# A two-layer decoder trunk: the seven-product combinations of the FFN output weights, formed by accumulating loads into the weight ring instead of on VectorE through a scratch tensor

## The chip, the cores and the metric

One core of a Trainium2 chip. The metric is the device time of one execution in microseconds. The kernel before was run three times; the median is given with the lowest and the highest. One further execution was profiled; all rows below are of that one.

## The reference

Two layers of a decoder on x of 512 rows by 1024 columns, float32. Layer 0 mixes by RetNet retention (4 heads) and MoBA block attention (4 heads), layer 1 by forgetting attention (8 heads). Each mixer is followed by a dense SwiGLU FFN, and each sub-layer is x + RMSNorm(f(RMSNorm(x))). What the change touches is the second matmul of the FFN:

```python
def swiglu(h, w_in, w_out):
    gu = h @ w_in
    g, u = jnp.split(gu, [FFN_HIDDEN], axis=-1)
    return (jax.nn.silu(g) * u) @ w_out
```

## The kernel before, in words

All weights stream through one ring of 8 slots of 128 x 1024 float32 (512 KB), `w_raw`, in the order in which PE uses them, 240 chunks numbered from 0. SyncE loads chunk c when chunk c-8 has been used (L351 to L364). ScalarE copies it to `w_hi` in the rounded matmul type (`high`, L513), then the difference `w_lo` is formed in place over `w_raw`: by GpSimd (`low`, L387) for most chunks, by VectorE (L1051) for products 1 to 5 of the FFN's output. A float32 product is three matmuls: high times high, low times high, high times low (`exact`, L1321).

Each engine's program is one in-order queue. Stages in order: projections of layer 0 (chunks 0 to 27: values, eight rotated queries and keys, eight plain ones, gate, values), attention, output projection, FFN input (44 chunks), FFN output (42 chunks), and the same again for layer 1.

The FFN's output is a 2 x 2 block product in the seven-product form (Strassen-Winograd). Sides A11, A12, A21, A22 are halves of the hidden activations, weights W11, W12, W21, W22 are blocks of the output matrix of 11 x 512 columns for each of the 128 partitions. Four sums of either kind are needed:

- Left sides: VectorE forms them in `sides` (L1012), then ScalarE and VectorE split them into high and low (`split`).
- Right sides: four combinations of the W blocks, called T1 to T4, are made by `fold` (L1003). There are 11 folds a layer, 22 in all. Fold g takes a 512-column strip of all four blocks, 1 MB, loaded by SyncE into one of two `stage` buffers (L372), runs four subtractions on VectorE in place, and SyncE stores the result, 1 MB, into the DRAM scratch `fold_t` (L375). Folds 0 to 6 are spread over the projections of layer 0, folds 7 to 14 over the FFN input of layer 0, 15 to 21 over that of layer 1. `fold_moves` places their loads and stores between SyncE's weight loads; a stage load waits until the store of the same buffer has landed (L371).
- FFN output, product n of 7: six chunks each, five of 1024 columns and one of 512. `PRODUCTS` (L92) says for each whether its weight comes from `fold_w`, the plain blocks, or from `fold_t`.

```python
PRODUCTS = ((False, W11), (True, T2), (True, T1), (True, T3), (False, W22), (True, T4), (False, W21))
```

The results of products are joined in PSUM by accumulation and by ten `merge` operations a layer on VectorE (L1065).

Also on the way: ScalarE issues at L744 a DMA that writes `bias_rows`, a row of 640 elements for each of 4 heads broadcast to 128 copies, 1.3 MB, to DRAM, and at L748 its skewed re-read into `rel`.

Lines that the prediction's steps touch: L351 to L375 (SyncE's loop), L387 (`low`), L391, L513 to L517 (`high`), L744, L1003 to L1019 (`fold`, `sides`), L1055 (VectorE's low part), L1065 (`merge`), L1136 (the last operation of a rotated query or key), L1323 to L1325 (the three matmuls of `exact`), L1482 (`product`).

Of the kernel before, what the change touches and what calls it, by code (L numbers as in the profile page):

```python
# [30 lines left out]
F32 = mybir.dt.float32  # L31
F32R = mybir.dt.float32r
BF16 = mybir.dt.bfloat16
ALU = mybir.AluOpType
# [3 lines left out]
P = 128  # L38
# [6 lines left out]
FH = FT // 2  # L45
# [17 lines left out]
RING = 8  # L63
# [26 lines left out]
T1, T3, T4, T2 = range(4)  # L90

PRODUCTS = ((False, W11), (True, T2), (True, T1), (True, T3), (False, W22), (True, T4), (False, W21))  # L92
PIECES = ((0, 4), (4, 8), (8, FH))

FOLDS = 11
FOLD_FROM = (0, 7, 15, 22)
FOLD_BASE = (0, FIN0, FIN1)
FOLD_EVERY = (6, 5, 5)


def fold_phase(g):

    return sum(g >= f for f in FOLD_FROM[1:])


def fold_used(g, store):

    phase = fold_phase(g)
    return FOLD_BASE[phase] + 1 + FOLD_EVERY[phase] * (g - FOLD_FROM[phase]) // 2 + (4 if store else 0)


def fold_moves(c):

    used = c + 1 - RING
    return ([(g, True) for g in range(2 * FOLDS) if fold_used(g, True) == used]
            + [(g, False) for g in range(2 * FOLDS) if fold_used(g, False) == used])


def folds_until(g, side):

    return sum(i % 2 == side for i in range(g))

# [21 lines left out]

def lows_by_pool(c):

    return sum(not on_vector(i) for i in range(c + 1))
# [7 lines left out]
def build(nc, x_in, weights, fold_w, gate_rows, norms, gn_gain, rel_bias, forget_bias, ident_in, mask_in, decay_in,  # L155
# [5 lines left out]
    fold_t = nc.dram_tensor("fold_t", [2, 4, P, FH * SEQ], F32, kind="Internal")  # L161

    with ExitStack() as ctx:
# [10 lines left out]
        def arena(name, shape, kib, dt=F32):  # L174
# [32 lines left out]
        stages = [[arena(f"stage_{phase}_{side}", [P, 4, SEQ], at + 8 * side) for side in range(2)]  # L207
                  for phase, at in enumerate((40, 66, 66))]
# [38 lines left out]
        raw_landed = [sem(f"raw_landed{i}") for i in range(RING)]  # L247
        hi_done, lo_done, chunk_used = sem("hi_done"), sem("lo_done"), sem("chunk_used")
# [35 lines left out]
        fold_landed = [sem(f"fold_landed{side}") for side in range(2)]  # L284
        fold_stored = [sem(f"fold_stored{side}") for side in range(2)]
        folded, vec_lo = sem("folded"), sem("vec_lo")
# [50 lines left out]
        @block.sync  # L337
        def _(sp):
            sp.dma_start(x[:, 0], x_tiles[0]).then_inc(x_landed[0], 16)
            sp.dma_start(x[:, 1], x_tiles[1]).then_inc(x_landed[1], 16)  # L340
            sp.dma_start(gain_pre[:], norms[0, 0].partition_broadcast(P)).then_inc(gain_pre_landed, 16)
            sp.dma_start(w_raw[:, 0], weights[0]).then_inc(raw_landed[0], 16)
            sp.dma_start(onehot[0:BUCKETS + 1, :], onehot_in).then_inc(rel_in_landed, 16)
            sp.dma_start(rel_table[0:BUCKETS + 1, :], rel_bias).then_inc(rel_in_landed, 16)
            sp.dma_start(w_raw[:, 1], weights[1]).then_inc(raw_landed[1], 16)
            sp.dma_start(x[:, 2], x_tiles[2]).then_inc(x_landed[2], 16)
            sp.dma_start(w_raw[:, 2], weights[2]).then_inc(raw_landed[2], 16)
            sp.dma_start(x[:, 3], x_tiles[3]).then_inc(x_landed[3], 16)
            sp.dma_start(w_raw[:, 3], weights[3]).then_inc(raw_landed[3], 16)
            sp.dma_start(rotary[:], rotary_in).then_inc(rotary_landed, 16)  # L350
            for c in range(AHEAD, N_CHUNKS):  # L351
                if c >= RING:
                    sp.wait_ge(chunk_used, c + 1 - RING)
                at = fout(c)
                if at is None:
                    source = weights[c if c < FOUT0 else c - 42]
                else:
                    layer, n, i = at
                    folded_t, which = PRODUCTS[n]
                    if folded_t:  # L360
                        sp.wait_ge(fold_stored[0], 16 * folds_until(FOLDS * (layer + 1), 0))
                        sp.wait_ge(fold_stored[1], 16 * folds_until(FOLDS * (layer + 1), 1))
                    source = (fold_t.ap() if folded_t else fold_w)[layer, which][:, i * CHUNK:i * CHUNK + width(c)]
                sp.dma_start(w_raw[:, c % RING, 0:width(c)], source).then_inc(raw_landed[c % RING], 16)  # L364
                for g, store in fold_moves(c):
                    layer, side = g // FOLDS, g % 2
                    part, held = slice(g % FOLDS * SEQ, (g % FOLDS + 1) * SEQ), stages[fold_phase(g)][side][:]
                    if not store:

                        if g >= 2:  # L370
                            sp.wait_ge(fold_stored[side], 16 * folds_until(g, side))  # L371
                        sp.dma_start(held, fold_w[layer].rearrange("b p k -> p b k")[:, :, part]).then_inc(fold_landed[side], 16)  # L372
# [11 lines left out]
        def _(pool):  # L384
            steps = [0]

            def low(c, group=0):  # L387

                n = width(c)
                pool.wait_ge(hi_done, group * RING + (c + 1))  # L390
                nc.gpsimd.tensor_tensor(w_lo[:, c % RING, 0:n], w_raw[:, c % RING, 0:n],  # L391
                                        w_hi[:, c % RING, 0:n].bitcast(F32), ALU.subtract).then_inc(lo_done, 1)

# [100 lines left out]
            lows(FOUT0 + 36, V1)  # L494
# [5 lines left out]
            lows(FOUT1 + 36, N_CHUNKS)  # L500
# [4 lines left out]
        def _(act):  # L505
# [245 lines left out]
            act.wait_ge(fold_stored[1], 16 * folds_until(FOLD_FROM[1], 1))  # L751
# [13 lines left out]
            def copy_moba_v(t):  # L765
                if t == 0:
                    act.wait_ge(fold_stored[0], 16 * folds_until(FOLD_FROM[1], 0))
# [103 lines left out]
        def _(vec):  # L871
# [131 lines left out]
            def fold(g):  # L1003

                w11, w12, w21, w22 = (stages[fold_phase(g)][g % 2][:, i, :] for i in range(4))
                vec.wait_ge(fold_landed[g % 2], 16 * folds_until(g + 1, g % 2))
                own(nc.vector.tensor_tensor(w11, w12, w11, ALU.subtract))
                own(nc.vector.tensor_tensor(w12, w22, w12, ALU.subtract))
                own(nc.vector.tensor_tensor(w22, w22, w11, ALU.subtract))
                nc.vector.tensor_tensor(w21, w21, w22, ALU.subtract).then_inc(folded, 1)  # L1010

            def sides(p):  # L1012
# [3 lines left out]
                nc.vector.tensor_tensor(s1, a21, a22, ALU.add)  # L1016
                own(nc.vector.tensor_tensor(a21, a11, a21, ALU.subtract))  # L1017
                own(nc.vector.tensor_tensor(a11, s1, a11, ALU.subtract))
                nc.vector.tensor_tensor(s4, a12, a11, ALU.subtract).then_inc(sides_done, 1)  # L1019

            def ffn(layer):

                tile0 = FT * layer
                for p in range(FT):
                    if p == FH:

                        for side in range(2):
                            vec.wait_ge(fold_stored[side], 16 * folds_until(FOLD_FROM[layer + 2], side))
# [4 lines left out]
                    if p < FH:  # L1033
# [3 lines left out]
                        for g in range(FOLD_FROM[layer + 1], FOLD_FROM[layer + 2]):  # L1037
                            if 2 * p + 1 <= fold_used(g, False) + 2 - FINS[layer] <= 2 * p + 2:
                                fold(g)
# [7 lines left out]
            def ffn_out(layer):  # L1047
# [17 lines left out]
                def merge(to, bank, held):  # L1065
                    nc.vector.tensor_tensor(to, ps[:, bank, :], held, ALU.add).then_inc(merged, 1)
# [14 lines left out]
                for t in range(2):  # L1081
                    vec.wait_ge(chunk_used, c0 + 18)
                    vec.wait_ge(merged, 10 * layer + t + 1)
                    merge(work[:, 2 + t, :], 5 + 2 * t, work[:, t, :])
# [4 lines left out]
                for t in range(2):  # L1089
                    vec.wait_ge(chunk_used, c0 + 24)  # L1090
                    vec.wait_ge(merged, 10 * layer + 2 + t + 1)
                    merge(ps[:, 1 + 2 * t, :], 2 * t, work[:, 2 + t, :])
                low(30, 36)
                half_scale(b, (0, 1))
                for t in range(2):
                    vec.wait_ge(chunk_used, c0 + 30)
                    merge(ps[:, 5 + 2 * t, :], 5 + 2 * t, work[:, t, :])
                half_scale(b, (2, 3))
                for t in range(2):
                    vec.wait_ge(chunk_used, c0 + 36)  # L1100
                    merge(ps[:, 2 * t, :], 2 * t, work[:, t, :])
# [20 lines left out]
            fold(0)  # L1122
            vec.wait_ge(rotary_landed, 16)
            for i in range(2 * RET):
# [12 lines left out]
                if i % 3 == 2:  # L1137
                    fold(i // 3 + 1)
            for i in range(2 * MOBA):
                vec.wait_ge(chunk_used, QK0 + 2 * RET + i + 1)  # L1140
                evacuate(moba_qk[:, i, :], 2 * (i % 4) + 1, SCALE if i < MOBA else None)
                if i % 3 == 0:
                    fold(i // 3 + 3)
            fold(6)
# [756 lines left out]
```

## Time and profile before

| | |
|---|---|
| median of 3 runs | 1195.18 us (1194.8 to 1196.22) |
| profiled execution, its own time | 1195.71 us |
| span of that execution | 1193.9 us |
| mean granted TensorE clock | 0.992 of full speed |
| DMA moved | 187.31 MB |

The span is from the first to the last instruction of the profile; some 1.8 us of the execution's own time lie around it. PE is the matmul unit, PEld its weight loads, DVE is VectorE, ACT ScalarE, POOL GpSimd, SP SyncE; a q behind an engine's name marks its DMA-issuing queue. Matmuls are pipelined, so the duration of one (about 0.39 us) is longer than the distance to the next. An idle time of an engine that isn't the bound costs nothing.

### The profile page before, as it was taken

Reading aid. Unit: us, or ns where it says so; the run is one execution under the profiler, and the core shown is the slowest. Engines: PE = TensorE matmul, PEld = TensorE weight load, DVE = VectorE, ACT = ScalarE, POOL = GpSimd, SP = SyncE. Lnnn points to the kernel's source line nnn. Section 1 sums busy time; section 2 is a strip of 40 time slices with the busy share of each in tenths; the row PEclk is TensorE's granted clock in tenths of the full one; section 3 lists DMA queues with packets and bytes.
Section 4 is the critical chain, followed back from the end, with each engine's and each line's share of the span. In section 5 each row is a group of like instructions: output and inputs, shape, how many; then the busy total and the mean of one; then the engine's idle time right before and its main releaser. Section 6 shows DMA issues by size and latency. Waiting matters only on the chain.

```text
span 1193.9 us, 13835 instructions
## 1 busy us (share of the span) xinstructions
PE 1167.4 (98%) x5434; PEld 965.6 (81%) x5434; DVE 670.9 (56%) x823; ACT 447.7 (37%) x681; POOL 477.8 (40%) x268
## 2 busy tenths in 40 slices
PE   8986999999999999999999999999999999999998
PEld 6874888789888888888888888778988888888886
DVE  3725526443757456566654854753474726556673
ACT  5202235544223222266454332553433222225642
POOL 4605644255554444400187443014554444441004
PEclk9997999999999999999999999999999999999999
DMA  7637931216677423256674234111667533235663
GB/s 272 224 66 235 354 116 56 84 56 229 229 246 260 144 88 103 82 169 193 194 290 142 89 101 165 36 36 53 207 238 242 200 134 97 96 94 151 192 195 118
DMA packets 63647, 187.31 MB, mean 157 GB/s; under 512 B 5059, under 2 KB 5315, under 8 KB 63340
## 3 DMA queue, kind: packets, MB, share of 16 engines
q1 hardware_dynamic: 59320, 173.38, 43.8%
q10 hardware_dynamic: 4276, 13.26, 3.9%
q8 instruction: 31, 0.51, 0.2%
q14 instruction: 20, 0.16, 0.0%
HBM read 160.13 MB, written 26.49 MB: 156 GB/s over the span
## 4 chain that ended last, share of the span: by engine, by line
PE 92%; DMA 5%; DVE 1%; POOL 0%; ACT 0%; SPq 0%; issue 0%; DVEq 0%; POOLq 0%
PE ps L1323 28%; PE ps L1324 28%; PE ps L1325 28%; DMA fold_t<-stage 3%; PE ps L1588 2%; PE ps L1554 2%; DMA stage<-fold_w 2%; PE ps L1572 1%; PE ps L1360 1%; DMA w_raw<-weights 1%; PE ps L1690 0%; PE ps L1668 0%; DVE stage L1010 0%; PE ps L1552 0%; PE ps L1693 0%; PE ps L1680 0%
## 5 line engine op out<-in xcount | busy, mean ns | idle before, releaser
L391 POOL TENSOR_TENSOR w_lo<-w_raw,w_hi 128x1024 fp32r<-128x1024 f32 (+1 forms) x179 | 436.2, 2447 | 630.9 <-ACT w_hi L517 628.8
L1323 PE MATMUL ps<-h_hi,w_hi 128*128 128x512 f32 (+1 forms) x1008 | 385.6, 383 | 14.9 <-DVE ret_qk L1136 8.9
L1324 PE MATMUL ps<-h_lo,w_hi 128*128 128x512 f32 (+1 forms) x1008 | 383.7, 381 | 0.0
L1325 PE MATMUL ps<-h_hi,w_lo 128*128 128x512 f32 (+1 forms) x1008 | 383.5, 380 | 0.0
L517 ACT ACTIVATE w_hi<-w_raw 128x1024 fp32r<-128x1024 f32 x240 | 244.9, 1031 | 325.3 <-DMA w_raw<-weights 250.0
L1323 PEld LDWEIGHTS ps<-h_hi,w_hi 128*128 128x128 f32 x1008 | 190.7, 189 | 52.2 <-DVE ret_qk L1136 9.4
L1325 PEld LDWEIGHTS ps<-h_hi,w_lo 128*128 128x128 f32 x1008 | 190.6, 189 | 36.0
L1324 PEld LDWEIGHTS ps<-h_lo,w_hi 128*128 128x128 f32 x1008 | 190.8, 189 | 35.6 <-issue 0.2
L1031 DVE TENSOR_TENSOR prod<-work,ps 128x512 f32<-128x512 f32 x44 | 30.3, 688 | 190.9 <-ACT work L684 190.9
L684 ACT ACTIVATE work<-ps 128x512 f32<-128x512 f32 x44 | 26.3, 598 | 251.7 <-PE ps L1325 251.7
L1325 PE MATMUL ps<-w_hi,prod_r 128*128 128x512 f32 x308 | 119.8, 389 | 0.0
L1323 PE MATMUL ps<-w_hi,h_hi 128*128 128x512 f32 x288 | 115.1, 400 | 0.1
L1325 PE MATMUL ps<-w_hi,h_lo 128*128 128x512 f32 x288 | 112.3, 390 | 0.0
L1324 PE MATMUL ps<-w_lo,h_hi 128*128 128x512 f32 x288 | 112.1, 389 | 0.0
L1055 DVE TENSOR_TENSOR w_lo<-w_raw,w_hi 128x1024 fp32r<-128x1024 f32 (+1 forms) x60 | 65.7, 1131 | 32.4 <-ACT w_hi L517 32.3
L1323 PE MATMUL ps<-w_hi,prod_r 128*128 128x512 f32 x176 | 68.6, 390 | 0.0
L1324 PE MATMUL ps<-w_lo,prod_r 128*128 128x512 f32 x176 | 68.5, 389 | 0.0
L1325 PEld LDWEIGHTS ps<-w_hi,prod_r 128*128 128x128 f32 x308 | 57.8, 188 | 12.1
L1323 PEld LDWEIGHTS ps<-w_hi,h_hi 128*128 128x128 f32 x288 | 54.1, 188 | 12.0 <-POOL w_lo L391 1.0
L1325 PEld LDWEIGHTS ps<-w_hi,h_lo 128*128 128x128 f32 x288 | 54.1, 188 | 11.4
L1324 PEld LDWEIGHTS ps<-w_lo,h_hi 128*128 128x128 f32 x288 | 54.2, 188 | 11.0 <-issue 0.2
L1017 DVE TENSOR_TENSOR prod<-prod 128x256 f32<-128x256 f32 x22 | 53.2, 2420 | 0.0
(152 smaller groups left out, 1229.9 us busy)
## 6 DMA issues: line engine op xcount, KB each, us to landing
w_raw<-weights SPq DMA_DIRECT2D x156, 512.0 KB, 3.4
stage<-fold_w SPq DMA_DIRECT2D x22, 1024.0 KB, 6.3
fold_t<-stage SPq DMA_DIRECT2D x22, 1024.0 KB, 6.3
w_raw<-fold_t SPq DMA_DIRECT2D x40, 512.0 KB, 4.2
w_raw<-fold_w SPq DMA_DIRECT2D x30, 512.0 KB, 4.2
x<-x_in SPq DMA_DIRECT2D x4, 512.0 KB, 6.3
gain_post<-norms ACTq DMA_DIRECT2D x4, 512.0 KB, 4.0
w_raw<-fold_t SPq DMA_DIRECT2D x8, 256.0 KB, 2.8
```

Of the source, the lines that this page charges most:

```text
L391: nc.gpsimd.tensor_tensor(w_lo[:, c % RING, 0:n], w_raw[:, c % RING, 0:n], w_hi[:, c % RING, 0:n].bitcast(F32), ALU.subtract).then_inc(lo_ ...
L517: nc.scalar.activation(w_hi[:, c % RING, 0:n], w_raw[:, c % RING, 0:n], ACT.Copy).then_inc(hi_done, 1)
L684: nc.scalar.activation(work[:, p % 2, :], ps[:, 2 * p if p < 2 else 1 + 4 * (p % 2), :], ACT.Silu).then_inc(silu_done, 1)
L1017: own(nc.vector.tensor_tensor(a21, a11, a21, ALU.subtract))
L1031: nc.vector.tensor_tensor(prod[:, p // FH:p // FH + 4:3, p % FH, :], halves_of(work[:, p % 2, :], 2 * P), halves_of(ps[:, up_bank, :], 2 * ...
L1055: nc.vector.tensor_tensor(w_lo[:, c % RING, 0:n], w_raw[:, c % RING, 0:n], w_hi[:, c % RING, 0:n].bitcast(F32), ALU.subtract).then_inc(vec ...
L1323: mm(to, held[0], moved[0], start=start, stop=False, skip_group_check=more)
L1324: mm(to, held[0], moved[1], start=False, stop=False, skip_group_check=more)
L1325: return mm(to, held[1], moved[0], start=False, stop=stop, skip_group_check=more)
L1360: last = nc.tensor.transpose(ps[:, 2 * t + k // 4, cols(k % 4)], rows_of(b, t, k), ident[:])
L1554: last = mm(ps[:, bank, 0:(i + 1) * P], q[:, h, cols(i)], k[:, h, 0:(i + 1) * P], start=True, stop=True)
L1588: last = mm(ps[:, 5 + 2 * (hd % 2), j * P:SEQ], v[:, j, h * HEAD:(h + 1) * HEAD], probs_t[:, h % 2, j, j * P:SEQ], start=j == 0, stop=j == ...
```

## The change

- `PRODUCTS` now gives for each product the plain blocks whose sum is its weight. The first block is loaded by SyncE as any chunk is; each further one is a DMA issued by GpSimd out of `fold_w` into the same ring slot with `accum_op=ALU.add`, waited for before the next is issued.
- `fold_t`, the stage buffers, `fold`, `fold_moves` and every semaphore and wait of theirs are gone.
- ScalarE's `high` of such a chunk waits for all its additions.
- The weights are plain sums because the signs have moved: `sides` and `merge` subtract where they added, and the other way round, with the same number of operations on the same shapes.
- GpSimd makes the low parts of products 0 and 6 as before; those of product 6 come at the end of `sums`.

```diff
-PRODUCTS = ((False, W11), (True, T2), (True, T1), (True, T3), (False, W22), (True, T4), (False, W21))
+PRODUCTS = ((W11,), (W22, W12, W11), (W12, W11), (W22, W12), (W22,), (W22, W12, W11, W21), (W21,))
+def added(c):
+
+    at = fout(c)
+    return PRODUCTS[at[1]][1:] if at else ()
+
+
+def sums_until(c, steps=0):
+
+    return 16 * (sum(len(added(i)) for i in range(c % RING, c, RING)) + steps)
...
-                    folded_t, which = PRODUCTS[n]
-                    if folded_t:
-                        sp.wait_ge(fold_stored[0], 16 * folds_until(FOLDS * (layer + 1), 0))
-                        sp.wait_ge(fold_stored[1], 16 * folds_until(FOLDS * (layer + 1), 1))
-                    source = (fold_t.ap() if folded_t else fold_w)[layer, which][:, i * CHUNK:i * CHUNK + width(c)]
+                    source = fold_w[layer, PRODUCTS[n][0]][:, i * CHUNK:i * CHUNK + width(c)]
                 sp.dma_start(w_raw[:, c % RING, 0:width(c)], source).then_inc(raw_landed[c % RING], 16)
-                for g, store in fold_moves(c):
-                    layer, side = g // FOLDS, g % 2
-                    part, held = slice(g % FOLDS * SEQ, (g % FOLDS + 1) * SEQ), stages[fold_phase(g)][side][:]
-                    if not store:
-
-                        if g >= 2:
-                            sp.wait_ge(fold_stored[side], 16 * folds_until(g, side))
-                        sp.dma_start(held, fold_w[layer].rearrange("b p k -> p b k")[:, :, part]).then_inc(fold_landed[side], 16)
-                    else:
-                        sp.wait_ge(folded, g + 1)
-                        sp.dma_start(fold_t.ap()[layer].rearrange("b p k -> p b k")[:, :, part], held).then_inc(fold_stored[side], 16)
...
+            def add(c, step):
+
+                layer, n, i = fout(c)
+                pool.wait_ge(raw_landed[c % RING], 16 * (c // RING + 1))
+                if step:
+                    pool.wait_ge(summed[c % RING], sums_until(c, step))
+                pool.dma_start(w_raw[:, c % RING, 0:width(c)],
+                               fold_w[layer, added(c)[step]][:, i * CHUNK:i * CHUNK + width(c)],
+                               accum_op=ALU.add).then_inc(summed[c % RING], 16)
+
+            def sums(c0):
+
+                for tick in range(38):
+                    for c in range(c0 + max(6, tick + 4), c0 + min(36, tick + 7)):
+                        step = tick + 6 - (c - c0)
+                        if step < len(added(c)):
+                            add(c, step)
+                    if tick >= 32:
+                        low(c0 + 4 + tick)
...
             lows(FOUT0, FOUT0 + 6)
-            lows(FOUT0 + 36, V1)
+            sums(FOUT0)
...
                 act.wait_ge(raw_landed[c % RING], group * 16 + 16 * (c // RING + 1))
+                if added(c):
+                    act.wait_ge(summed[c % RING], sums_until(c, len(added(c))))
...
-            act.wait_ge(fold_stored[1], 16 * folds_until(FOLD_FROM[1], 1))
...
-            def fold(g):
-
-                w11, w12, w21, w22 = (stages[fold_phase(g)][g % 2][:, i, :] for i in range(4))
-                vec.wait_ge(fold_landed[g % 2], 16 * folds_until(g + 1, g % 2))
-                own(nc.vector.tensor_tensor(w11, w12, w11, ALU.subtract))
-                own(nc.vector.tensor_tensor(w12, w22, w12, ALU.subtract))
-                own(nc.vector.tensor_tensor(w22, w22, w11, ALU.subtract))
-                nc.vector.tensor_tensor(w21, w21, w22, ALU.subtract).then_inc(folded, 1)
...
-                nc.vector.tensor_tensor(s1, a21, a22, ALU.add)
+                nc.vector.tensor_tensor(s1, a21, a22, ALU.subtract)
                 own(nc.vector.tensor_tensor(a21, a11, a21, ALU.subtract))
-                own(nc.vector.tensor_tensor(a11, s1, a11, ALU.subtract))
+                own(nc.vector.tensor_tensor(a11, a11, s1, ALU.subtract))
...
-                    merge(work[:, t, :], 2 * t, work[:, t, :])
+                    merge(work[:, t, :], ps[:, 2 * t, :], ALU.subtract, work[:, t, :])
...
```

## Rows read from the trace of the kernel before

**Rows 1.** The page: span, and each engine's busy us, share and instructions.
```profile
span 1193.9 us, 13835 instructions
PE 1167.4 (98%) x5434; PEld 965.6 (81%) x5434; DVE 670.9 (56%) x823; ACT 447.7 (37%) x681; POOL 477.8 (40%) x268
```

**Rows 2.** Waits of PE, whole span: us in total, times, longest.
```profile
PE ps L1323 <- DVE ret_qk L1136: 8.9, 1, 8.9
PE ps L1323 <- POOL w_lo L391: 6.0, 1, 6.0
PE ps L1600 <- DMA ident<-ident_in: 4.9, 1, 4.9
PE ps L1360 <- DVE work L918: 0.8, 1, 0.8
```

**Rows 3.** Windows: stretch, its us, busy us and instructions by engine, clock, DMA.
```profile
core 0: us, PE busy (x) PEld busy (x) DVE busy (x) ACT busy (x) POOL busy (x), PEclk, DMA share, GB/s
36.00:43.00 7.00, 7.00 (x33) 5.79 (x32) 5.83 (x8) 3.19 (x3) 5.12 (x3) 1.00 1.03 405
60.00:80.00 20.00, 20.00 (x90) 16.58 (x89) 7.25 (x11) 0.00 (x0) 0.00 (x0) 1.00 0.25 45
84.00:116.00 32.00, 17.07 (x55) 13.08 (x54) 12.64 (x15) 6.35 (x6) 12.98 (x6) 0.73 0.68 209
512.96:617.40 104.44, 104.44 (x466) 86.60 (x465) 69.91 (x75) 62.03 (x78) 22.22 (x19) 1.00 0.69 214
556.48:571.44 14.96, 14.96 (x67) 12.39 (x66) 10.82 (x12) 10.97 (x12) 0.00 (x0) 1.00 0.66 193
1043.00:1147.50 104.50, 104.50 (x462) 86.52 (x461) 73.31 (x71) 49.77 (x56) 17.10 (x8) 1.00 0.50 149
```

**Rows 4.** The chain that ended last, 36 to 130 us: start, us, what.
```profile
41.94 2.79 DVE stage L1010
44.73 0.02 issue
44.75 39.58 DMA fold_t<-stage
84.33 0.02 issue
84.34 18.66 DMA stage<-fold_w
103.01 0.02 issue
103.03 0.70 DVE stage L1007
...
107.98 0.70 DVE ret_qk L1136
108.68 0.04 issue
108.72 0.79 PE ps L1323
```

**Rows 5.** Timeline of SyncE's DMA issues, 30 to 125 us.
```profile
33.35 0.44 SPq L372 DMA_DIRECT2D stage<-fold_w  x1
34.34 3.05 SPq L364 DMA_DIRECT2D w_raw<-weights  x3
37.43 0.65 SPq L372 DMA_DIRECT2D stage<-fold_w  x1
42.50 0.33 SPq L364 DMA_DIRECT2D w_raw<-weights  x1
44.75 0.38 SPq L375 DMA_DIRECT2D fold_t<-stage  x1
47.94 5.77 SPq L364 DMA_DIRECT2D w_raw<-weights  x2
84.34 0.38 SPq L372 DMA_DIRECT2D stage<-fold_w  x1
84.77 4.28 SPq L364 DMA_DIRECT2D w_raw<-weights  x1
```

**Rows 6.** Timeline of ScalarE, 36 to 125 us, in brackets idle time before.
```profile
43.09 0.76 ACTq L744 DMA_DIRECT2D bias_rows<-bias_row  x1
47.49 1.06 ACT L517 ACTIVATE w_hi<-w_raw 128x1024 fp32r<-128x1024 f32 x1 [3.35 <-DMA w_raw<-weights]
88.37 1.06 ACT L517 ACTIVATE w_hi<-w_raw 128x1024 fp32r<-128x1024 f32 x1 [39.82 <-DMA w_raw<-weights]
92.39 1.06 ACT L517 ACTIVATE w_hi<-w_raw 128x1024 fp32r<-128x1024 f32 x1 [2.96 <-DMA w_raw<-weights]
```

**Rows 7.** DMA issues: count, KB each, median us to landing; SyncE's issue durations.
```profile
w_raw<-weights SPq DMA_DIRECT2D x156, 512.0 KB, 3.4
stage<-fold_w SPq DMA_DIRECT2D x22, 1024.0 KB, 6.3
fold_t<-stage SPq DMA_DIRECT2D x22, 1024.0 KB, 6.3
w_raw<-fold_t SPq DMA_DIRECT2D x40, 512.0 KB, 4.2
w_raw<-fold_w SPq DMA_DIRECT2D x30, 512.0 KB, 4.2
L364 SPq DMA_DIRECT2D w_raw<-fold_w x36: 327/328/333, 474.9 to 1169.3; - x36
```

**Rows 8.** The stage buffers' instructions: ns min/median/max, first and last start.
```profile
L1007 DVE TENSOR_TENSOR stage<-stage x22: 680/686/2276, 39.5 to 944.3; 128x512 f32<-128x512 f32 x22
L1008 DVE TENSOR_TENSOR stage<-stage x22: 691/2884/2894, 40.5 to 945.0; 128x512 f32<-128x512 f32 x22
```

**Rows 9.** The page's costliest groups: busy, mean ns, idle before.
```profile
L391 POOL TENSOR_TENSOR w_lo<-w_raw,w_hi 128x1024 fp32r<-128x1024 f32 (+1 forms) x179 | 436.2, 2447 | 630.9 <-ACT w_hi L517 628.8
L517 ACT ACTIVATE w_hi<-w_raw 128x1024 fp32r<-128x1024 f32 x240 | 244.9, 1031 | 325.3 <-DMA w_raw<-weights 250.0
L1055 DVE TENSOR_TENSOR w_lo<-w_raw,w_hi 128x1024 fp32r<-128x1024 f32 (+1 forms) x60 | 65.7, 1131 | 32.4 <-ACT w_hi L517 32.3
```

More of the change, by code:

```diff
@@ L89 @@
 W11, W12, W21, W22 = range(4)
-T1, T3, T4, T2 = range(4)
-PRODUCTS = ((False, W11), (True, T2), (True, T1), (True, T3), (False, W22), (True, T4), (False, W21))
+PRODUCTS = ((W11,), (W22, W12, W11), (W12, W11), (W22, W12), (W22,), (W22, W12, W11, W21), (W21,))
 PIECES = ((0, 4), (4, 8), (8, FH))
[L95 to L121, printed above, removed]
 def fout(c):
@@ L160, in build @@
     forget_rows = nc.dram_tensor("forget_rows", [FOX, SEQ], F32, kind="Internal")
-    fold_t = nc.dram_tensor("fold_t", [2, 4, P, FH * SEQ], F32, kind="Internal")
     with ExitStack() as ctx:
@@ L206, in build @@
         prod_r = arena("prod_r", [P, 8, FH, 2 * P], 0, F32R)
-        stages = [[arena(f"stage_{phase}_{side}", [P, 4, SEQ], at + 8 * side) for side in range(2)]
-                  for phase, at in enumerate((40, 66, 66))]
         x = sb("x", [P, TILES, DIM])
@@ L247, in build @@
         raw_landed = [sem(f"raw_landed{i}") for i in range(RING)]
+        summed = [sem(f"summed{i}") for i in range(RING)]
         hi_done, lo_done, chunk_used = sem("hi_done"), sem("lo_done"), sem("chunk_used")
@@ L282, in build @@
             sem(n) for n in ("silu_done", "product_done", "product_hi", "product_ready"))
-        fold_landed = [sem(f"fold_landed{side}") for side in range(2)]
-        fold_stored = [sem(f"fold_stored{side}") for side in range(2)]
-        folded, vec_lo = sem("folded"), sem("vec_lo")
+        vec_lo = sem("vec_lo")
         sides_done, side_hi, side_ready = sem("sides_done"), sem("side_hi"), sem("side_ready")
@@ L499, in _ @@
             lows(FOUT1, FOUT1 + 6)
-            lows(FOUT1 + 36, N_CHUNKS)
+            sums(FOUT1)
             boundary(4)
@@ L765, in copy_moba_v @@
             def copy_moba_v(t):
-                if t == 0:
-                    act.wait_ge(fold_stored[0], 16 * folds_until(FOLD_FROM[1], 0))
                 if t < TILES - 1:
@@ L1024, in ffn @@
                 for p in range(FT):
-                    if p == FH:
-                        for side in range(2):
-                            vec.wait_ge(fold_stored[side], 16 * folds_until(FOLD_FROM[layer + 2], side))
                     vec.wait_ge(silu_done, tile0 + p + 1)
@@ L1036, in ffn @@
                                                 prod_r[:, HI11, p, :].bitcast(F32), ALU.subtract).then_inc(product_ready, 1)
-                        for g in range(FOLD_FROM[layer + 1], FOLD_FROM[layer + 2]):
-                            if 2 * p + 1 <= fold_used(g, False) + 2 - FINS[layer] <= 2 * p + 2:
-                                fold(g)
                     else:
@@ L1063, in split, with merge @@
                                                 ALU.subtract).then_inc(side_ready, 1)
-                def merge(to, bank, held):
-                    nc.vector.tensor_tensor(to, ps[:, bank, :], held, ALU.add).then_inc(merged, 1)
+                def merge(to, one, op, other):
+                    nc.vector.tensor_tensor(to, one, other, op).then_inc(merged, 1)
                 split(0)
@@ L1083, in ffn_out @@
                     vec.wait_ge(merged, 10 * layer + t + 1)
-                    merge(work[:, 2 + t, :], 5 + 2 * t, work[:, t, :])
+                    merge(work[:, 2 + t, :], ps[:, 5 + 2 * t, :], ALU.add, work[:, t, :])
                 low(24, 26)
@@ L1091, in ffn_out @@
                     vec.wait_ge(merged, 10 * layer + 2 + t + 1)
-                    merge(ps[:, 1 + 2 * t, :], 2 * t, work[:, 2 + t, :])
+                    merge(ps[:, 1 + 2 * t, :], work[:, 2 + t, :], ALU.subtract, ps[:, 2 * t, :])
                 low(30, 36)
@@ L1096, in ffn_out @@
                     vec.wait_ge(chunk_used, c0 + 30)
-                    merge(ps[:, 5 + 2 * t, :], 5 + 2 * t, work[:, t, :])
+                    merge(ps[:, 5 + 2 * t, :], ps[:, 5 + 2 * t, :], ALU.add, work[:, t, :])
                 half_scale(b, (2, 3))
@@ L1100, in ffn_out @@
                     vec.wait_ge(chunk_used, c0 + 36)
-                    merge(ps[:, 2 * t, :], 2 * t, work[:, t, :])
+                    merge(ps[:, 2 * t, :], ps[:, 2 * t, :], ALU.subtract, work[:, t, :])
             pre(0, 0)
@@ L1121, in _ @@
                 evacuate(ret_v[:, t, :], 2 * t)
-            fold(0)
             vec.wait_ge(rotary_landed, 16)
@@ L1136, in _ @@
                 nc.vector.tensor_tensor(to, to, turned[:], ALU.add).then_inc(evacuated, 1)
-                if i % 3 == 2:
-                    fold(i // 3 + 1)
             for i in range(2 * MOBA):
@@ L1141, in _ @@
                 evacuate(moba_qk[:, i, :], 2 * (i % 4) + 1, SCALE if i < MOBA else None)
-                if i % 3 == 0:
-                    fold(i // 3 + 3)
-            fold(6)
             vec.wait_ge(tables_landed, 16 * 4)
```

## The prediction

> **What bounds the kernel now.** Per-engine totals first: PE is busy 98% of the span, every other engine 56% or less [rows 1]. So only two things can move the end: the little time in which PE stands or runs slow, and new waits put in front of it. Next, who PE waits for: four waits, and only 8.9 us (for VectorE's rotated keys, L1136) and 6.0 us (for a low part, L391) touch this change [rows 2]. The third view, the stages, puts them between 84 and 116 us: 55 matmuls in 32 us at a granted clock of 0.73, where 60 to 80 us has 90 in 20 us at 1.00 [rows 3]. At 4.5 matmuls a microsecond those 55 need 12.2 us, so **19.8 us are lost there**: 14.9 us standing, and about 4.9 us at the lower of the two clock levels after each stop. The chain of waits names the cause: fold 0 on VectorE, its store of 39.6 us, the load of fold 2 (18.7 us), fold 2, then the rotation PE waits for [rows 4]. SyncE's timeline shows the same: the weight loads of 47.9 and 53 us go out, then nothing until 84.3 us, when the store has landed and the next stage load may start [rows 5]. That store is slow because the broadcast of the bias rows, issued on ScalarE's queue at 43.1 us [rows 6], keeps 4 of 16 DMA engines busy: DMA share 0.25 [rows 3].
>
> In both output stages of the FFN (512.96 to 617.40 us, 1043.00 to 1147.50 us) PE is busy all the time at clock 1.00 [rows 3]. VectorE is busy 69.9 and ScalarE 62.0 of 104.4 us: neither bounds. A product, six chunks of which the last is a half, takes 14.96 us: 5.5 chunks of 2.72 us. DMA carries one chunk for each.
>
> **What goes, at the front.** 22 folds, 22 loads and 22 stores of 1 MB [rows 7, 8], and every wait on them. Each fold is four VectorE operations, 0.69 us alone, up to 2.9 us beside GpSimd [rows 8]. From the second layer of folds on all this lies under a PE that is busy anyway, and is worth nothing. At the front it is the 19.8 us. What is late next there? The weight loads now share the four engines with the bias rows alone. Two chunks that did share them were ready 4.0 us apart (ScalarE starts at 88.37 and 92.39 us [rows 6]), and PE takes 24 matmuls, 5.3 us, for a chunk of this stage, so the ring keeps up once its turn comes. The chunk issued at 47.9 us, behind the 1 MB store, was ready at 88.4 us; PE ran dry at 86. Without the store it should be far earlier. If it isn't, the first stop stays (6.0 us and half the slow time), and only 11 us are gained. I take **−19.8 us**, with 11 as the other end.
>
> The signs moved in `sides` and `merge` keep the number and the shape of VectorE's operations: 0.
>
> **What comes, in the output stages.** 42 accumulating loads a layer, 84 in all: two for each chunk of product 1, one for products 2 and 3, three for product 5. No row shows an accumulating load, nor a DMA issued by GpSimd, so both are bounded.
>
> *Transfer.* At full load the DMA engines move 405 GB/s (36 to 43 us, share 1.03 [rows 3]), so a 512 KB chunk takes 1.29 us of all of them. Accumulating costs one such pass if the add is free, three if it is a load, a read of what is there and a separate write. I take **two passes, 2.58 us**: two streams must be read and one written, and in every row a move pairs one read with one write.
>
> *Issue to landing.* A chunk out of fold_w lands in 4.2 us at the median [rows 7], so 2.9 us lie around its 1.29 us of moving. GpSimd's issue is between SyncE's 0.33 us and a whole low part, 2.45 us [rows 7, 9].
>
> *The queue.* GpSimd issues in order: step 2 of chunk c, step 1 of c+1, step 0 of c+2, and each step above 0 waits until the step before of its own chunk has landed. In product 1 step 1 of a chunk is issued only after step 0, issued one tick before with a step 1 ahead of it. So a chunk takes one tick: two accumulates behind each other plus the landing, 2×2.58 + 2.9 = **8.06 us**, where PE needs 2.72. In product 5 the queue alone would give the same 8.06, but three accumulates and a plain load must move per chunk: 3×2.58 + 1.29 = **9.03 us**, the larger. In products 2 and 3 nothing waits for a step, and supply is 2.58 + 1.29 = **3.87 us**.
>
> *The cover.* A chunk is loaded when the one eight before is used: 7 chunks, one of them a half, 17.7 us ahead of PE. Of that 4.2 us go to the load, 1.1 us to the high part, 1.1 us to the low part on VectorE [rows 7, 9]. Eleven are left: two steps for a single chunk, not a stream at 8 us a chunk. ScalarE's high of such a chunk now waits, and behind it on its queue stand the splits of the sides and all later highs, then VectorE's lows and PE. SyncE waits for chunk_used alone, so it refills only as PE advances.
>
> The sum for a layer: product 1, 5.5×8.06 = 44.3 against 14.96, +29.4; products 2 and 3, 21.3 each, together +12.7; product 5, 5.5×9.03 = 49.7, +34.7; products 0, 4 and 6 unchanged. **+76.8 us a layer, +153.5 in two.** What product 4 lets the ring get ahead is set against the clock falling where PE stands and against both queues sharing the engines. The profiled execution took 1195.7 us (span 1193.9 [rows 1]): 1195.7 − 19.8 + 153.5 = 1329.4; against the median, 0.5 lower, **1329**. A measurement can tell about 0.2% from no change, 2.4 us.
>
> The Trainium skill ("Collectives: The Full Stack", The bandwidth ceiling) says that a reduce step of the DMA needs two source reads and so gets half the rate of a copy; no row here shows an accumulate. By that rule the term would be the 2.58 us taken; by the free add alone it would be 1.29 us and the sum that of the second case below.
>
> **The rivals.**
> - *The add is free, the queue still serialises.* One pass, the 4.2 us landing, an issue of 0.33 us: a tick is 4.5 us in product 1, 24.8 us, +9.8; product 5 must move 4×1.29 = 5.16 us per chunk, 28.4 us, +13.4; products 2 and 3 need 2.58 us a chunk, under 2.72, +0. 23.2 a layer, +46.4 us: **1222 us**, more where queues collide. For it: the engines are 31 to 50% idle here [rows 3]. Against: two reads.
> - *Three passes.* Ticks of 10.6 us in product 1, 5.16 us in 2 and 3, 12.9 us in 5: +43.3, +26.8, +56.0, +252 us in all; with the small gain at the front **1437 us**. A slow descriptor loop on GpSimd would look alike and only decides beyond about 9 us per three issues.
> - *Faster: the ring's lead swallows the steps.* One mechanism: the eleven microseconds of cover, filled anew in products 0 and 4, hide what a free add loses in products 1 and 5. It decides where less than 9.9 us a layer (half of 19.8) stays visible. If all eleven count in full, 9.8 goes to 0 and 13.4 to 2.4: +4.8 us in two layers, **1181 us**. For it: plain loads of the same size out of `weights` land in 3.4 us, and the ring has never run dry here [rows 3, 7]. Against: the two or three steps themselves use the cover, 8.4 or 12.6 us at 4.2 us each.
> - *It doesn't do what it says at the front*: the bias rows, not the folds, hold the weight loads and both stops stay. Then 1349 us; it is in the range.
>
> Beside the landing of 4.2 us: the Trainium skill ("DMA: Bandwidth & Descriptors", Anatomy of one DMA) has a fit, 2.0 us plus the bytes at 436 GB/s for a DMA of GpSimd, from which an estimate of 3.2 us follows for 512 KB; the rows are longer, and by the fit the free add would come to some 1211 us.
>
> **Chances.** Two passes 0.50; free add 0.20; three passes or more 0.19, of which 0.09 beyond 1437; the lead swallows the steps, wholly or in part, 0.11, of which 0.07 faster, 0.01 within 0.2%, 0.03 slower but under 1222. Left out of **1222 to 1437** are 0.09 and 0.11. Faster 0.07, same 0.01, slower 0.92.
>
> **What would show it.** Right: no PE wait between 80 and 110 us, and the 60 to 140 us stretch at clock 1.00; a chain that runs through accumulating loads in both output stages; products 1 and 5 some 44 and 50 us long, 2 and 3 some 21, 0 and 6 still 15; ScalarE's highs waiting for the accumulate; clock 0.5 in parts of these stages. Wrong on the size of a pass: accumulate packets that take as long as plain ones. Wrong on the queue: products 1 and 5 as long as their bytes at 405 GB/s say, 21 and 28 us. Wrong altogether: PE busy at 1.00 through both output stages.

## The result, and the profile after

The changed kernel takes **1374.24 us** (median of 4 runs, 1372.3 to 1378.4) against 1194.99 us: ratio **1.152**, 95% interval 1.146 to 1.158. Slower, as forecast, and inside the range; 45 us more than the 1329 us forecast. One of the four runs of the kernel before took 1186.2 us, the other three 1194.8 to 1196.2; no profile shows why, and the interval of the ratio holds it.

The page of the changed kernel: span, busy times, slices of PE, clock and DMA, two of the DMA queues with packets, MB and share of 16 engines' span, and three DMA issues with their median us to landing.

```profile
span 1376.6 us, 13819 instructions
PE 1226.3 (89%) x5434; PEld 994.8 (72%) x5434; DVE 538.1 (39%) x735; ACT 446.4 (32%) x681; POOL 543.7 (39%) x352
...
PE   8999999999999985884689999999999999658646
PEclk9999999999999996897899999999999999869868
DMA  6553012422223377989734241123222223879893
...
q1 hardware_dynamic: 36088, 127.24, 26.8%
q0 software_dynamic: 12096, 40.38, 16.3%
...
w_raw<-weights SPq DMA_DIRECT2D x156, 512.0 KB, 3.3
w_raw<-fold_w SPq DMA_DIRECT2D x70, 512.0 KB, 6.0
w_raw<-fold_w POOLq DMA_DIRECT2D x70, 512.0 KB, 7.9
```

PE was 98% busy [rows 1] and is 89% busy. Two dents stand in its slices, one for each output stage of the FFN, with the clock down and DMA up. The rest of the program is at 9, its very first slice excepted, and the dent at the front is gone. VectorE lost 133 us of work, which bought nothing. The new queue q0 is GpSimd's.

Waits of PE, whole span:

```profile
PE ps L1282 <- DVE w_lo L1020: 103.1, 32, 8.4
PE ps L1282 <- issue: 29.8, 10, 6.2
PE ps L1319 <- DVE gate_x L899: 5.4, 1, 5.4
PE ps L1559 <- DMA ident<-ident_in: 4.7, 1, 4.7
```

Against [rows 2]: the waits for rotated keys and for GpSimd's low part are gone, and PE waits 103 us for VectorE's low parts of the summed chunks. The 29.8 us under `issue`, for which the profile names no releaser, are the stops before the first matmul of products 2 to 6, five in each layer. One step further back, over all engines:

```profile
ACT w_hi L501 <- DMA w_raw<-fold_w: 275.0, 52, 19.2
DVE w_lo L1020 <- ACT w_hi L501: 246.0, 47, 10.7
POOL w_raw L362 <- DMA w_raw<-fold_w: 233.0, 38, 16.0
```

So neither VectorE nor ScalarE is late by itself: the high part waits for the last addition, and GpSimd (L362, the issue of an addition) waits for the one before.

Windows of the changed kernel: the front, then products 0 to 5 of layer 0's output, each from its first matmul to the next product's.

```profile
84.00:116.00 32.00, 32.00 (x143) 26.51 (x142) 4.15 (x6) 8.49 (x8) 19.11 (x8) 1.00 0.49 150
493.37:508.63 15.26, 14.92 (x66) 12.01 (x64) 6.76 (x9) 4.40 (x5) 1.72 (x2) 1.00 0.99 250
508.63:558.76 50.13, 25.59 (x66) 18.00 (x67) 9.96 (x9) 12.02 (x14) 11.48 (x13) 0.73 0.80 174
558.76:579.20 20.44, 17.45 (x66) 13.12 (x67) 11.07 (x11) 8.56 (x9) 5.23 (x6) 0.92 1.06 262
579.20:602.22 23.02, 17.76 (x67) 13.22 (x67) 11.17 (x12) 12.43 (x14) 2.62 (x3) 0.90 0.87 249
602.22:624.79 22.57, 18.08 (x67) 14.09 (x67) 13.74 (x14) 4.00 (x5) 4.38 (x5) 0.88 0.88 211
624.79:676.84 52.05, 26.81 (x67) 19.04 (x67) 8.22 (x10) 8.87 (x14) 13.05 (x14) 0.67 0.84 176
```

The front has 143 matmuls where 55 stood [rows 3], and layer 0's output begins at 493.4 us instead of 513.0: **19.6 us gained**, 19.8 forecast. The products took 15.3, 50.1, 20.4, 23.0, 22.6 and 52.1 us, where the forecast had 15.0, 44.3, 21.3, 21.3, 15.0 and 49.7.

Layer 1 is like it. The stretch from the start of its output stage to the end of the span, in the changed kernel and then in e1_no_adds (below, without any addition):

```profile
1166.32:1376.60 210.28, 133.64 (x462) 100.05 (x460) 71.16 (x76) 56.80 (x73) 52.59 (x56) 0.80 0.79 186
1063.60:1173.90 110.30, 104.70 (x462) 86.35 (x461) 70.18 (x76) 57.38 (x73) 16.40 (x15) 0.99 0.55 172
```

That is 100.0 us in layer 1. The stage begins 102.7 us later than in e1 (1166.3 against 1063.6), and that is layer 0's loss. The forecast had 76.8 us a layer.

Why the first stop went too is in ScalarE's timeline. The bias rows go out at 41.5 us; the first weight chunk behind them is ready at 61.8 us, not 88.4 [rows 6], and the next ones 4.0 us apart, quicker than PE uses them:

```profile
41.53 0.75 ACTq L728 DMA_DIRECT2D bias_rows<-bias_row  x1
61.83 1.06 ACT L501 ACTIVATE w_hi<-w_raw 128x1024 fp32r<-128x1024 f32 x1 [19.25 <-DMA w_raw<-weights]
65.84 1.06 ACT L501 ACTIVATE w_hi<-w_raw 128x1024 fp32r<-128x1024 f32 x1 [2.95 <-DMA w_raw<-weights]
69.85 1.06 ACT L501 ACTIVATE w_hi<-w_raw 128x1024 fp32r<-128x1024 f32 x1 [2.95 <-DMA w_raw<-weights]
```

GpSimd in product 5 shows the tick. One addition (step 2 of a chunk) at 638.27, two (step 1 of the next, step 0 of the one after) at 640.77; the next step 2, which waits for the landing of the step 1 of 640.77, goes at 648.77: 10.5 us a tick.

```profile
638.27 0.89 POOL L362 DMA_DIRECT2D w_raw<-fold_w  x1 [5.70 <-DMA w_raw<-fold_w]
640.77 1.76 POOL L362 DMA_DIRECT2D w_raw<-fold_w  x2 [1.60 <-DMA w_raw<-fold_w]
648.77 0.86 POOL L362 DMA_DIRECT2D w_raw<-fold_w  x1 [6.24 <-DMA w_raw<-fold_w]
651.28 1.79 POOL L362 DMA_DIRECT2D w_raw<-fold_w  x2 [1.65 <-DMA w_raw<-fold_w]
```

### The profile page after: what moved, and what is told of

Same layout as the page of the kernel before. It is cut to its first block and busy times, and to the rows that moved or that the text cites. A ratio compares the mean times of both kernels' runs of the same rounds, so it can differ in the third digit from the quotient of the medians.

```text
span 1376.6 us, 13819 instructions
## 1 busy us (share of the span) xinstructions
PE 1226.3 (89%) x5434; PEld 994.8 (72%) x5434; DVE 538.1 (39%) x735; ACT 446.4 (32%) x681; POOL 543.7 (39%) x352
## 3 DMA queue, kind: packets, MB, share of 16 engines
q0 software_dynamic: 12096, 40.38, 16.3%
## 5 line engine op out<-in xcount | busy, mean ns | idle before, releaser
L353 POOL TENSOR_TENSOR w_lo<-w_raw,w_hi 128x1024 fp32r<-128x1024 f32 (+1 forms) x179 | 427.7, 2405 | 456.9 <-ACT w_hi L501 455.2
L362 POOL DMA_DIRECT2D w_raw<-fold_w x84 | 74.4, 965 | 293.5 <-DMA w_raw<-fold_w 233.0
L1282 PE MATMUL ps<-w_hi,side_a 128*128 128x512 f32 x88 | 53.1, 603 | 105.9 <-DVE w_lo L1020 95.4
L1284 PE MATMUL ps<-w_hi,prod_r 128*128 128x512 f32 x308 | 138.0, 448 | 0.0
L1282 PEld LDWEIGHTS ps<-w_hi,side_a 128*128 128x128 f32 x88 | 25.2, 287 | 123.3 <-DVE w_lo L1020 106.6
L1282 PE MATMUL ps<-w_hi,prod_r 128*128 128x512 f32 x176 | 73.8, 419 | 18.3 <-issue 13.7
L1284 PEld LDWEIGHTS ps<-w_hi,prod_r 128*128 128x128 f32 x308 | 69.3, 225 | 17.1
L1283 PE MATMUL ps<-w_lo,prod_r 128*128 128x512 f32 x176 | 71.8, 408 | 0.0
## 6 DMA issues: line engine op xcount, KB each, us to landing
gate_w_a<-gate_rows ACTq DMA_DIRECT2D x1, 2048.0 KB, 10.6
```

The lines of the kernel that those rows point to most:

```text
L362: pool.dma_start(w_raw[:, c % RING, 0:width(c)], fold_w[layer, added(c)[step]][:, i * CHUNK:i * CHUNK + width(c)], accum_op=ALU.add).then_ ...
L1282: mm(to, held[0], moved[0], start=start, stop=False, skip_group_check=more)
L1283: mm(to, held[0], moved[1], start=False, stop=False, skip_group_check=more)
L1284: return mm(to, held[1], moved[0], start=False, stop=stop, skip_group_check=more)
```

## The experiments

Eleven kernels. The kernel before was run again with each group of them; its median lay at 1195.4 to 1195.8 us. A stop of PE is given as the wait that the profile lists.

| kernel | us, median | ratio to before, 95% |
|---|---|---|
| changed kernel | 1374.24 | 1.146 to 1.158 |
| e1_no_adds | 1175.81 | 0.9823 to 0.9856 |
| e2_plain | 1279.87 | 1.069 to 1.073 |
| e3_newest_first | 1316.63 | 1.098 to 1.103 |
| e4_one_add | 1232.05 | 1.030 to 1.033 |
| e5_only_p5 | 1283.69 | 1.071 to 1.075 |
| e6_folds_later | 1184.17 | 0.9886 to 0.9919 |
| e7_high_before_split | 1377.75 | 1.151 to 1.155 |
| e8_plain_newest | 1246.52 | 1.040 to 1.045 |
| e9_stores_late | **1175.93** | 0.9821 to 0.9848 |
| e10_lows_on_vector | 1379.06 | 1.152 to 1.155 |
| e11_first_chunks | 1206.00 | 1.007 to 1.010 |

**e1_no_adds**: the front's gain by itself.

```diff
-PRODUCTS = ((W11,), (W22, W12, W11), (W12, W11), (W22, W12), (W22,), (W22, W12, W11, W21), (W21,))
+PRODUCTS = ((W11,), (W22,), (W12,), (W22,), (W22,), (W22,), (W21,))
```

> Left out: all 84 accumulating loads, so each product 1, 2, 3, 5 uses one plain block of the weights. My theory (the folds cost 19.8 us at the front and nothing else, all of the loss sits in the accumulating loads): 1195.2 - 19.8 = 1175 us, no wait of PE between 80 and 110 us, both output stages 104.4 us. Rival (the moved signs, GpSimd's other queue order or the missing gap at the front cost something of their own): 1180 us or more.

1175.81 us: the front is worth 19.6 us, and everything else, **198.4 us**, is the price of the 84 additions. Moved signs and lost gaps cost nothing that shows.

**e2_plain**: plain loads in GpSimd's queue, so the sums are left out.

```diff
-                               accum_op=ALU.add).then_inc(summed[c % RING], 16)
+                               ).then_inc(summed[c % RING], 16)
```

> The same 84 DMAs of GpSimd with every wait in place, but as plain loads that overwrite instead of accumulating: the sums are left out, the bytes out of HBM and the queue stay. Two-pass theory (an accumulating load occupies the DMA engines twice as long as a plain one, and this sets the tick): products 1 and 5 fall to about 25 and 28 us, 2 and 3 to 15, total 1222 to 1245 us. Rival (what costs is that GpSimd issues and waits in order, whatever the load does): landing stays near 8 us, total above 1330 us.

1279.87 us, between the two: both expectations missed. The bytes are the same, but the queue's line on the page now reads:

```profile
q0 software_dynamic: 11200, 40.38, 9.1%
...
w_raw<-fold_w POOLq DMA_DIRECT2D x70, 512.0 KB, 5.2
```

9.1% of 1278.7 us is 116 us of the 16 engines, against 16.3% of 1376.6 us, 224 us, for the accumulating loads: **1.93 times**. The same pair with the newest chunk first, e3 and e8 below, gives 1.87 times. That is the term of two passes. Per 512 KB it is 2.9 and 1.5 us, where the sum had 2.58 and 1.29. The DMA share itself passes 1 in places (1.06 in product 2), so this is no clean rate.

The Trainium skill ("Collectives: The Full Stack", The bandwidth ceiling) gives a reduce step half the rate of a copy, for its two source reads; the ratio measured here agrees.

But 104 us of the loss stay with single passes. They hold the queue's waits and the bytes together, and this run doesn't tell them apart. A plain load also holds GpSimd for 0.54 us, an accumulating one for 0.88 us (medians), so the 94 us between the kernels aren't the second pass alone.

By the fit of the Trainium skill ("DMA: Bandwidth & Descriptors", Anatomy of one DMA) a DMA of GpSimd of 512 KB would land in 3.2 us, an estimate; with the other traffic here the plain one landed in 5.2 us.

**e3_newest_first**: the order within a tick.

```diff
-                    for c in range(c0 + max(6, tick + 4), c0 + min(36, tick + 7)):
+                    for c in reversed(range(c0 + max(6, tick + 4), c0 + min(36, tick + 7))):
```

> Only the order within a tick is turned round: step 0 of chunk c+2 first, then step 1 of c+1, then step 2 of c. Queue theory (in product 1 a step waits for a step issued one tick before with another accumulate ahead of it): product 1 goes from 50 to about 37 us (5.5 x 6.45 us of transfer), product 5 from 52 to about 50 us, total about 1345 us. Supply theory (the DMA engines are busy in any case and set both): no change, 1370 to 1378 us.

1316.63 us, **58 us faster** with the same DMAs and the same waits; twice what the queue theory expected. Windows of product 1, then of products 4 and 5 together, each of the two by itself, and last both together in the changed kernel:

```profile
507.90:546.76 38.86, 22.45 (x68) 15.66 (x67) 11.34 (x11) 14.49 (x17) 11.71 (x14) 0.82 1.06 255
586.32:646.50 60.18, 40.43 (x125) 30.29 (x126) 20.44 (x22) 11.95 (x16) 15.71 (x18) 0.76 0.98 222
586.32:613.53 27.21, 17.97 (x66) 13.98 (x67) 13.70 (x14) 3.95 (x5) 7.01 (x8) 0.81 0.99 227
613.53:646.50 32.97, 22.45 (x59) 16.31 (x60) 6.75 (x8) 8.00 (x11) 8.70 (x10) 0.71 0.97 219
```

```profile
602.22:676.84 74.62, 44.89 (x133) 33.12 (x133) 21.96 (x24) 12.88 (x19) 17.43 (x19) 0.73 0.85 187
```

Product 1 went from 50.1 to 38.9 us; 37 was worked out. Products 4 and 5 went from 74.6 to 60.2 us, which I had put at 2 us: the DMA share rose from 0.85 to 0.98. Product 5 was not at the limit of its transfers in the changed kernel, so taking the larger of two limits there was wrong. Product 5 by itself even took 33.0 us, less than the 49.7 that its transfers were to need, while product 4 took 27.2: a good part of product 5's additions run while PE is in product 4, so their transfers must be set against both products together.

**e8_plain_newest**: both edits.

> Both at once: plain loads in place of accumulating ones (the sums are left out) and the newest chunk first within a tick. Theory (pass and queue are the two causes; what then stays is product 5's 4 x 1.29 us of moving per chunk and the stops between products): products 1 to 3 at 15 us, product 5 about 28 to 32 us, total 1205 to 1225 us. Rival (the three steps of product 5 one behind the other cost their landings in any order): product 5 over 38 us, total 1235 us or more.

1246.52 us, the rival's side. The four kernels make a table of loss over e1, in us:

| | oldest first | newest first |
|---|---|---|
| accumulating | 198.4 | 140.8 |
| plain | 104.1 | 70.7 |

The second pass costs 94 us in the one order and 70 in the other; the order 58 and 33. The difference for the second pass includes GpSimd's shorter issue. Even with both gone, 71 us stay: the landings of a chunk's steps one behind the other, and the bytes, in shares that no run tells apart.

**e4_one_add**: one addition for each chunk of products 1, 2, 3 and 5, and no step that waits for a step.

```diff
-PRODUCTS = ((W11,), (W22, W12, W11), (W12, W11), (W22, W12), (W22,), (W22, W12, W11, W21), (W21,))
+PRODUCTS = ((W11,), (W22, W12), (W12, W11), (W22, W12), (W22,), (W22, W12), (W21,))
```

> Left out: the second and third addition of products 1 and 5, so products 1, 2, 3 and 5 have one accumulating load per chunk, 48 in all instead of 84. My theory (without a step that waits for a step a chunk costs its transfer, 2.58 + 1.29 = 3.87 us against 2.72): each of the eight stretches is 21 us long instead of 15, total 1175 + 8 x 6.3 = 1225 us. Rival (each addition costs the same, 199 us over 84 additions, 2.4 us each): 1175 + 48 x 2.4 = 1290 us.

1232.05 us: 56 us for 48 additions, 1.2 us each, while the 36 second and third ones cost 142 us, 4.0 us each. So the price is not one per addition. Part of the difference is transfers: by the prediction's own terms the first additions lift a chunk from 2.72 to 3.87 us and each further one adds 2.58, which makes 51 and 85 us, both estimates. The first is near the 56 measured; of the 142 some 57 are left for steps that wait for steps, and e3 got 58 back by the order alone. The landings themselves were longer here, 9.5 us at the median against 7.8, and cost little, since no step stood behind them.

**e5_only_p5**: product 5 alone, out of a full ring.

```diff
-PRODUCTS = ((W11,), (W22, W12, W11), (W12, W11), (W22, W12), (W22,), (W22, W12, W11, W21), (W21,))
+PRODUCTS = ((W11,), (W22,), (W12,), (W22,), (W22,), (W22, W12, W11, W21), (W21,))
```

> Left out: every addition but the three of product 5, 36 accumulating loads in all. If the stretches simply add up, product 5 costs what it costs in the changed kernel, 52 us against 15, and the stop after product 6 stays: 1175 + 2 x (37 + 7) = 1263 us. Rival (a ring that is full when product 5 begins covers a good part of it, and the cost in the changed kernel comes from the run of five products): product 5 under 42 us, total under 1245 us.

1283.69 us, 54 us a layer: worse than adding up, outside both expectations. GpSimd's timeline at the start of product 5, which PE could have begun at 567.5 us:

```profile
556.79 1.08 POOL L362 DMA_DIRECT2D w_raw<-fold_w  x1 [68.83 <-DMA w_raw<-fold_w]
566.12 1.75 POOL L362 DMA_DIRECT2D w_raw<-fold_w  x2 [8.26 <-DMA w_raw<-fold_w]
573.81 0.88 POOL L362 DMA_DIRECT2D w_raw<-fold_w  x1 [5.94 <-DMA w_raw<-fold_w]
```

The first chunk's base has landed by 556.8 us, 10.7 us ahead of PE. Its steps go at 556.8, 566.1 and 573.8, and its high part starts at 579.7: 22.9 us for three landings. PE stands 14.0 us before the first chunk alone. In the changed kernel that stop is 4.2 us, since PE comes to it later.

**e11_first_chunks**: additions for the first chunk of products 1 and 5 only.

```diff
-    return PRODUCTS[at[1]][1:] if at else ()
+    return PRODUCTS[at[1]][1:] if at and at[2] == 0 and at[1] in (1, 5) else ()
```

> Left out: all additions but those of the first chunk of products 1 and 5, two and three, so ten accumulating loads in all with plain traffic around them. Theory (an accumulating load lands 6 to 9 us after its issue, not in the 5.5 us of the sum, and the steps of one chunk eat the ring's lead): product 1's first chunk is still in time, product 5's comes 10 to 14 us late and PE restarts at the lower clock, total 1200 to 1210 us. Rival (lead of eleven microseconds and landings of 5.5 us as in the prediction: three steps come 5 us late): 1186 to 1190 us.

1206.00 us. The issues' row, and PE's longest group of waits:

```profile
DMA to landing us min/median/max: 5.6/6.4/9.3
```

```profile
PE ps L1282 <- issue: 23.0, 2, 12.0
```

With plain traffic around it an accumulating load lands in 6.4 us at the median, not 5.5, and 7.8 in the crowd of the changed kernel. Three in a row are more than the lead: PE stands 11 to 12 us before product 5, once a layer, and ten DMAs cost 30 us.

**e7_high_before_split**: the stop of 4.1 us between products 3 and 4 (4.4 from the start of one matmul to the start of the next).

```diff
+                highs(c0 + 24, c0 + 26)
                 split(4)
                 split(5)
-                highs(c0 + 24, c0 + 32)
+                highs(c0 + 26, c0 + 32)
```

> The changed kernel; ScalarE makes the first two high parts of product 4 before the two splits of sides, not after them. Theory (the 4.4 us in which PE stands between products 3 and 4, and the lower clock after it, come from these splits, 5.5 us on ScalarE that used to lie under a ring with a lead): product 4 starts 3 to 4 us earlier and runs at full clock, 6 to 8 us a layer, total 1359 to 1363 us. Rival (product 5 is bound by its transfers and takes back what product 4 gains): 1370 to 1376 us.

1377.75 us, no gain; the theory fell. Product 4 did start without a gap, but PE then stood 2.7 us inside it and 10.6 us before product 5: the end of that stretch is set by product 5's additions.

**e10_lows_on_vector**: the stop of 5.4 us behind product 6 (`on_vector` up to product 6, VectorE's lows of its chunks around the last merges, none in `sums`).

> The changed kernel with the six low parts of product 6 on VectorE instead of GpSimd. Theory (the 5.8 us in which PE stands after product 6 come from GpSimd, whose six lows, 13 us, can only start when product 5's last sum has landed, and stand ahead of the norm's reciprocal roots): the stop goes in layer 0, the tail of layer 1 shortens, 5 to 9 us a layer, total 1358 to 1365 us. Rival (the stop is set by the norm's own chain): 1371 us or more.

1379.06 us (1375.0 to 1379.7), no gain either. The wait for `gate_x` vanished from PE's list, and the gap in front of product 6 grew from 1.1 to 3.5 us in either layer. Whoever makes these lows, they start when product 5's last sum has landed. What else it cost was not taken apart.

**e6_folds_later** and **e9_stores_late**: the kernel before, with scratch and folds, and only their places changed. e6 loads folds 2 to 4 after 16, 18 and 20 chunks used and puts nine folds into the first FFN input. e9:

```diff
-FOLD_FROM = (0, 7, 15, 22)
-FOLD_EVERY = (6, 5, 5)
+FOLD_FROM = (0, 4, 13, 22)
+FOLD_EVERY = (6, 4, 4)
+FIRST_USED = ((1, 15), (4, 16), (17, 21), (19, 23))
...
+    if phase == 0:
+        return FIRST_USED[g][store]
```

with VectorE's `fold(1)` after the third rotated tile, `fold(2)` after the seventh plain one and `fold(3)` at the end.

> The kernel before with its folds and scratch kept, and only their places changed: two folds early, the next three after 16, 18 and 20 chunks are used, when the store of the bias rows is over, nine (not eight) in the FFN input of layer 0, every two chunks. Theory (the 19.8 us at the front are lost because SyncE waits for a fold's store behind the bias rows, not because of the folds): 1175 to 1179 us, no wait of PE between 80 and 110 us. Rival (folds at that rate, or the bias rows themselves, stop PE elsewhere): 1185 us or more.

> The kernel before with folds and scratch kept; four folds stand in the projections, and the stores of the first two wait until 15 and 16 chunks are used, so that no 1 MB store stands ahead of a weight load while the bias rows are written; nine folds each in the two FFN inputs. Theory (the first stop at 86 us comes from the first fold's store, which stands ahead of the weight loads on SyncE's queue while the bias rows hold four DMA engines): no stop before 120 us, 1175 to 1178 us. Rival (the stop of 86 us comes from the bias rows alone, or nine folds in the second FFN input cost time): 1184 us or more.

e6 took 1184.17 us, short of its theory's 1175 to 1179, e9 **1175.93 us**. PE's waits in e6, then e9's window of the front:

```profile
PE ps L1326 <- POOL w_lo L394: 5.8, 1, 5.8
```

```profile
84.00:116.00 32.00, 32.00 (x143) 26.50 (x142) 4.15 (x6) 7.72 (x8) 17.15 (x8) 1.00 0.74 244
```

e6 loses the second stop and keeps the first, for which it still waits 5.8 us; e9 loses both. Ahead of that first stop the two differ in the stores of folds 0 and 1 alone. So the bias rows alone stop nothing: they do when a 1 MB store stands ahead of the weight loads in SyncE's queue (the first stop), or when SyncE waits for such a store (the second). e9 gives the full result, is as fast as the changed kernel without any addition (1175.81), and is 1.5 to 1.8% faster than the kernel before.

## Why the prediction was right, and where its size was off

- **Front, −19.8 us: right.** 19.6 by e1, and both stops by cause, by e6 and e9. The other end, 11 us, is near the 11.7 that e6 gained.
- **Two passes: right**, 1.93 and 1.87 by the queue's busy share.
- **The second output stage was misplaced.** The window 1043.00 to 1147.50 us [rows 3] holds 40 us of the FFN's input; layer 1's output stage runs from 1083.6 to 1188.0 us. The reading stands there too, with a DMA share of 0.57 and not 0.50:

```profile
1083.58:1188.00 104.42, 104.42 (x462) 86.34 (x460) 68.15 (x73) 56.60 (x71) 15.61 (x13) 1.00 0.57 171
```

- **Signs, VectorE's folds under cover: right**, nothing of them shows in e1.
- **The sum of the output stages, +153.5: too small; it measured +198.4.** Layer 0 passed its 76.8 us by 25.9: 5.8 in product 1, 7.6 in product 4 and 8.7 behind product 6, the last two of which the sum had at nothing. The term that was mis-sized, and not left out, is "issue to landing": 4.2 us of a plain load plus one more pass, 5.5 us, taken for a DMA of GpSimd. It measured 6.4 us in light traffic (e11) and 7.8 at the median in the changed kernel, and SyncE's base loads went from 4.2 to 6.0 us. Product 1 was 5.8 us longer; its ticks on GpSimd's timeline lasted 7.9 to 10.5 us, 9.3 on the mean, where the sum had 8.06. How much of that is a pass of more than 2.58 us and how much the landing around it, no run tells apart. That this chain sets the stretch can be read where the profile has it: the changed kernel's chain breaks off right at its end, but that of e10_lows_on_vector, with the same additions, runs through product 1 (490 to 560 us) like this, its longest pieces:

```profile
by line: DMA w_raw<-fold_w 86.3%; issue 10.1%; POOL w_raw L362 6.9%; POOLq L361 0.1%
498.82 10.52 DMA w_raw<-fold_w
510.49 10.55 DMA w_raw<-fold_w
522.18 7.47 DMA w_raw<-fold_w
530.87 7.67 DMA w_raw<-fold_w
539.76 6.91 DMA w_raw<-fold_w
```

  Each is an addition on its way: PE appears nowhere in it.
- **Product 5, "the larger" of queue and transfer: wrong in kind, 2.4 us off.** So its number came near partly by luck. The tick was 10.5 us; three accumulates and the landing remainder, 3×2.58 + 2.9 = 10.6, would fit it, but that was worked out afterwards. e3 shows that the order mattered there, and that the transfers would have let products 4 and 5 through in 60.2 us, where the sum had 64.7 and 74.6 were measured.
- **Product 4 at no cost: wrong**, 22.6 us instead of 15.0. PE starts it at the lower clock after a stop of 4.1 us (18.1 us busy, mean clock 0.88) and stands 4.2 us at its end. The ring reaches it without a lead, and product 5's first chunk needs three landings, 22.9 us in e5, of which a full lead hides 10.7.
- **Products 2 and 3: right**, 20.4 and 23.0 against 21.3.
- **Behind product 6**: a stop of 5.4 us in layer 0 that I had not seen, and the lower clock after it. From the start of product 6 on, layer 0 lost 8.7 us of its 102.7 (in products 0 to 5 it lost 94.0 us). The five errors of layer 0 (+5.8, −0.9, +1.7, +7.6, +2.4) and these 8.7 make 25.3 of the 25.9 us by which layer 0 passed the 76.8. Layer 1 passed it by 23.2 us. The sum of the two is 49 us; the profiled execution was the slowest of the four, 4 us over the median, which leaves the 45.
- **The rivals.** The ring's lead doesn't swallow the steps (e5, e11). The add isn't free, and 1222 us would have been too low even for a free one: e2 took 1280, e8 1247.

## What to carry to other kernels

Three additions into one ring slot are three landings behind each other, and the lead of this ring was about spent by two of them; price a chain of DMAs by measured landings, not by bytes. When one queue issues a rotating set of dependent DMAs, put those that wait longest last: the order alone was worth 58 us here. A small stall can be worth a look at where transfers stand in their queue: moving two stores behind a slow broadcast, and the folds after them to later places, gave all that removing the folds gave.

## What I had not expected of the hardware

An accumulating DMA issued by GpSimd holds it for 0.88 us (median), a plain one for 0.54. It landed in 7.8 us at the median (3.9 to 12.2), and plain loads of another queue beside it in 6.0 instead of 4.2. Long landings and a long run were not the same thing: e3 had the longer landings, 8.3 us at the median, and was 58 us faster. And the broadcast of the bias rows, during which the DMA share is 0.25 when little else moves [rows 3], does not stop weight loads beside it: they come 4.0 us apart, after ScalarE has waited 19.3 us for the first.
